# Layer-input normalisation: row sums taken from DVE's additions, squares on ACT, gain and shift vectors fetched after the first tile's rows, twenty wide products on PE

## The chip, the cores and the metric

The kernel runs on one core of a Trainium2 chip (trn2). The number that counts is the device time of one execution in microseconds; the median of three runs of the kernel before is 2159.62 us (2158.05 to 2159.68). Five engines work side by side and meet only at semaphores: PE (TensorE, matrix products and transposes), DVE (VectorE), ACT (ScalarE), POOL (GpSimd) and SP (SyncE, which only issues transfers here). Each engine takes its own instructions strictly in the order in which they are written: an instruction that waits holds everything behind it on that engine.

## The reference, cut to what matters

Two blocks are computed one after the other on 512 tokens of width 1024, in f32. The first is a hybrid layer that ends in a mixture of experts with two experts for each token. The second block begins with a layer normalisation and has two identical layers, each of which ends in a layer normalisation:

```
x = layer_norm_2(x, ln_in_g, ln_in_b)
for i in range(2):
    h = x @ w_in[i]                       # 1704 columns
    ... two attentions, first normalisation, gated feed-forward ...
    x = layer_norm_2(ALPHA * x + ffn + ple, ln2_g[i], ln2_b[i])

def layer_norm_2(x, g, b):                # eps 1e-5
    mu = x.mean(-1); var = square(x - mu).mean(-1)
    return (x - mu) * rsqrt(var + eps) * g + b
```

The change touches the normalisation at the head of the second block and the one that ends each of its two layers: three places, called here the entry, the join (end of layer 0, start of layer 1) and the tail (end of layer 1). It leaves alone the one in the middle of a layer.

## The kernel before, in words

The 512 tokens are four tiles (T = 4) of 128 rows. X[:, t] is the residual stream of tile t, 128 partitions by 1024 values. `bst` and `bag` hold statistics, `lrs` the reciprocal standard deviations, one column for each tile.

**Entry.** The experts scatter their rows to a buffer in device memory. When the last scatter is done, SP issues four loads of 1 MB (L826), one for each tile, into Yin[:, t, 0] and Yin[:, t, 1], the token's two expert rows; semaphore s_yin[t] tells of each. Behind them SP waits for b_free (PE's last expert product) and loads the gain and the shift, 512 KB each, broadcast to all partitions (L830, L831), then the first part of the layer's input weights (L838). ACT scales the second expert row of all four tiles, one after the other, each as its rows land (L1167, L1168). DVE does for each tile: first row times weight plus second row (L1707), times the gate (L1708), added to X (L1709), two halves of bn_stats (L1694), bn_aggr (L1696), which gives mean and variance, then (X - mean) * gain (L1700), a wait for the reciprocal deviation, and times that plus shift (L1702). POOL makes the reciprocal deviation by two instructions on 128x1 (L974 adds eps, L975 is the power -0.5). All of a tile is done before the next begins. Each finished tile adds one to layer_in.

**Layer loop.** ACT, DVE, PE, POOL and SP each run a loop over the two layers. PE begins a layer so, for each tile t: wait for layer_in, transpose the tile in two halves of four (`tile("xT", t)`, L2216), wait until ACT has copied both halves out of PSUM (`take_tile("xT", t)`, L1186), product with the first part of the weights (`project(t, 0)`, L2228, 296 columns), and after tile 1's also `project(0, 1)` (512 columns); then tiles 2 and 3. ACT's list in the loop begins with take_tile of tile 0, copy of its product (`take_in(0, 0)`, L1176), take_tile of tile 1, and so on.

**Layer end.** The down products of the feed-forward stand in eight PSUM banks, two halves for each tile. DVE adds each half to X (L1942), then does statistics, centring and scaling as at the entry, tile after tile, with POOL's two instructions between centring and scaling. After layer 1 SP stores each tile as layer_in tells of it.

The order around the change is written out by hand; no planner is involved. PE's order of accumulation banks comes from a table of uses that the change doesn't touch. A loop's body begins again by a jump on each engine.

## Time and profile before

| | us |
|---|---|
| median of three runs (2158.05 to 2159.68) | 2159.62 |
| the profiled execution, its own time | 2162.41 |
| its span in the trace | 2160.3 |
| PE busy | 1968.9 (91%) |
| DVE busy | 1124.6 (52%) |
| ACT busy | 725.5 (34%) |
| POOL busy | 149.1 (7%) |
| chain that ended last: PE / DVE | 78% / 13% of the span |

The span runs from the first to the last instruction of the trace; 2.1 us of the execution lie outside. "Busy" is the sum of an engine's instruction times. The chain that ended last is followed back from the last instruction, each step to what released it; its shares say what set the end of the kernel. A timeline row has the start in the span, the length, engine, line, operation, output and input by name and shape, the count of instructions that are merged in it, and in square brackets the idle time of the engine before it with what ended that. Most buffers of this kernel are views of one tensor, "arena", so lines tell them apart better than names do. In a name like L1702, 1702 is the line.

### The profile page before, as it was taken

What the parts mean: (1) busy time and instruction counts of PE and PEld (TensorE: products, weight loads), DVE (VectorE), ACT (ScalarE), POOL (GpSimd) and SP (SyncE); (2) the same over time, 40 slices, a digit from 0 to 9 for tenths busy, and PEclk for the clock granted to TensorE, in tenths of its full rate; (3) what the DMA queues carried; (4) which work ended last, traced back from release to release, by engine and by line L of the source; (5) the groups of instructions that cost most, each with busy time, mean ns of one, the idle gap of its engine ahead of it and who ended that gap; (6) DMA issues with size and microseconds to landing.
All of it is one profiled execution on the core that took longest, in us unless ns stands there. A gap on an engine that the chain in (4) does not pass through costs nothing.

```text
span 2160.3 us, 25297 instructions
## 1 busy us (share of the span) xinstructions
PE 1968.9 (91%) x8610; PEld 1397.3 (65%) x8614; DVE 1124.6 (52%) x1828; ACT 725.5 (34%) x1222; POOL 149.1 (7%) x157
## 2 busy tenths in 40 slices
PE   4997994799998698999999999999889999999995
PEld 2445644666665455655788887865566478888784
DVE  2787625688886788635222222367872522222235
ACT  2034421455554234533233332213353313333221
POOL 1000001133332100000000000010000000000001
PEclk9999996899999799999999999999999999999998
DMA  9162104699995700022033342250002103334220
GB/s 378 55 230 81 68 10 147 220 366 357 353 358 187 297 3 1 21 108 59 20 97 97 97 136 86 94 178 9 1 21 108 39 20 98 97 97 155 68 88 39
DMA packets 148060, 267.17 MB, mean 124 GB/s; under 512 B 11456, under 2 KB 108736, under 8 KB 134784
## 3 DMA queue, kind: packets, MB, share of 16 engines
q1 hardware_dynamic: 141776, 256.29, 33.6%
q0 software_dynamic: 6192, 9.70, 1.4%
q8 instruction: 51, 0.84, 0.2%
q14 instruction: 41, 0.34, 0.1%
HBM read 257.57 MB, written 20.97 MB: 129 GB/s over the span
## 4 chain that ended last, share of the span: by engine, by line
PE 78%; DVE 13%; issue 3%; ACT 2%; DMA 2%; POOL 1%; SPq 0%; DVEq 0%; ACTq 0%; POOLq 0%
PE bank L244 15%; PE bank L245 15%; PE bank L246 15%; PE bank L2343 5%; PE bank L2184 5%; PE bank L2228 5%; PE bank L2000 3%; DVE arena L1808 3%; PE bank L2089 2%; DVE arena L1807 2%; PE bank L1976 1%; PE bank L2315 1%; PE bank L2357 1%; DVE arena L1829 1%; DMA arena<-w_ada 1%
## 5 line engine op out<-in xcount | busy, mean ns | idle before, releaser
L244 PE MATMUL bank<-ht_hi,gate_up_hi 128*128 128x512 f32 x704 | 274.1, 389 | 2.8 <-ACT arena L1297 2.8
L245 PE MATMUL bank<-ht_lo,gate_up_hi 128*128 128x512 f32 x704 | 273.9, 389 | 0.0
L246 PE MATMUL bank<-ht_hi,gate_up_lo 128*128 128x512 f32 x704 | 273.9, 389 | 0.0
L2228 PE MATMUL bank<-arena 128*128 128x512 f32 (+3 forms) x640 | 194.9, 464 | 11.5 <-ACT arena L1186 6.4
L1623 DVE TENSOR_TENSOR expert_gate_up_lo<-expert_gate_up,expert_gate_up_hi 128x2048 fp32r<-128x2048 f32 x64 | 146.6, 2292 | 57.8 <-ACT expert_gate_up_hi L1113 55.2
L1884 DVE TENSOR_TENSOR arena<-arena,bank 128x512 f32 (+1 forms) x44 | 30.2, 687 | 272.0 <-ACT arena L1205 272.0
L2228 PEld LDWEIGHTS bank<-arena 128*128 128x128 f32 x640 | 114.7, 196 | 85.9 <-issue 64.3
L244 PEld LDWEIGHTS bank<-ht_hi,gate_up_hi 128*128 128x128 f32 x704 | 132.2, 188 | 31.2 <-issue 3.7
L246 PEld LDWEIGHTS bank<-ht_hi,gate_up_lo 128*128 128x128 f32 x704 | 132.2, 188 | 27.5
L245 PEld LDWEIGHTS bank<-ht_lo,gate_up_hi 128*128 128x128 f32 x704 | 132.2, 188 | 27.1
L1113 ACT CAST expert_gate_up_hi<-expert_gate_up 128x2048 fp32r<-128x2048 f32 x64 | 121.6, 1902 | 71.7 <-PE bank L246 71.6
L244 PE MATMUL bank<-down_hi,product_hi 128*128 128x512 f32 x352 | 138.2, 393 | 3.5 <-DVE arena L1884 3.5
L246 PE MATMUL bank<-down_hi,product_lo 128*128 128x512 f32 x352 | 138.1, 392 | 0.0
L245 PE MATMUL bank<-down_lo,product_hi 128*128 128x512 f32 x352 | 138.0, 392 | 0.0
L1878 DVE TENSOR_TENSOR gate_up_lo<-gate_up_whole,gate_up_hi 128x2048 fp32r<-128x2048 f32 x44 | 100.9, 2292 | 67.4 <-ACT gate_up_hi L1199 66.8
L1888 DVE TENSOR_TENSOR down_lo<-down_whole,down_hi 128x1024 fp32r<-128x1024 f32 x44 | 53.9, 1224 | 157.7 <-ACT product_hi L1213 157.7
L974 POOL TENSOR_SCALAR arena<-arena 128x1 f32<-128x1 f32 x20 | 23.1, 1157 | 1388.7 <-DVE arena L1696 1388.7
L2184 PE MATMUL bank<-arena 128*128 128x512 f32 x256 | 115.1, 592 | 0.7 <-ACT arena L1135 0.7
L2343 PE MATMUL bank<-arena 128*128 128x512 f32 x256 | 111.1, 593 | 1.7 <-ACT arena L1180 1.7
L244 PE MATMUL bank<-expert_gate_up_hi,window_hi 128*128 128x512 f32 x256 | 103.8, 405 | 2.8 <-DVE window_lo L1646 2.8
L1211 ACT CAST down_hi<-down_whole 128x1024 fp32r<-128x1024 f32 x44 | 46.1, 1048 | 164.1 <-PE bank L246 164.1
L245 PE MATMUL bank<-expert_gate_up_lo,window_hi 128*128 128x512 f32 x256 | 101.1, 395 | 0.0
(334 smaller groups left out, 3383.6 us busy)
## 6 DMA issues: line engine op xcount, KB each, us to landing
gate_up_whole<-w_gu SPq DMA_DIRECT2D x88, 512.0 KB, 5.1
expert_gate_up<-w_gate_e SPq DMA_DIRECT2D x32, 1024.0 KB, 6.9
expert_gate_up<-w_up_e SPq DMA_DIRECT2D x32, 1024.0 KB, 9.5
arena<-w_down_e SPq DMA_DIRECT2D x32, 1024.0 KB
down_whole<-w_down SPq DMA_DIRECT2D x44, 512.0 KB, 3.5
arena<-w_ada SPq DMA_DIRECT2D x5, 4096.0 KB, 20.6
arena<-w_in SPq DMA_DIRECT2D x4, 2048.0 KB, 16.0
arena<-w_o SPq DMA_DIRECT2D x2, 4096.0 KB, 13.0
```

The costliest lines, as they stand in the source:

```text
L244: pe.matmul(ps, xh, wh, start=start, stop=False)
L245: pe.matmul(ps, xh, wl, start=False, stop=False)
L246: return pe.matmul(ps, xl, wh, start=False, stop=stop)
L1113: act.copy(ring_hi[half], ring[s][:, :, 4 * half:4 * half + 4]).then_inc(m_whi, 1)
L1623: dve.tensor_tensor(ring_lo[s][:, :, c4], ring[s][:, :, c4], ring_hi[half].bitcast(F32), ALU.subtract).then_inc(m_wlo, 1)
L1808: own.link(dve.match_replace(sc, top8, sc, TAKEN))
L1878: dve.tensor_tensor(gu_lo[s], gu[s], gu_hi[s].bitcast(F32), ALU.subtract).then_inc(f_lo, 1)
L1888: dve.tensor_tensor(dn_lo[f % 2], w_dn[:, f % DN_SLOTS], dn_hi[f % 2].bitcast(F32), ALU.subtract)
L2000: ins = pe.matmul(ps[:], w_in[:, c, c0 + m * P:c0 + (m + 1) * P], HT[:, c], start=c == 0, stop=c == C8 - 1)
L2184: ins = pe.matmul(bank[4 + 2 * (s % 2) + half][:], AT[:, s % 2, c], ring_d[s % 2][:, c, 512 * half:512 * half + 512], start=c == 0, stop=c ...
L2228: ins = pe.matmul(ps[:, 0:b - a], HT[:, c, t * P:(t + 1) * P], w_in2[j][:, c], start=c == 0, stop=c == C8 - 1)
L2343: ins = pe.matmul(ps[:], HT[:, m, t * P:(t + 1) * P], w_o2[:, m, 512 * half:512 * half + 512], start=m == 0, stop=m == C8 - 1)
```

## The change

At the three places the statistics are no longer made by bn_stats and bn_aggr. The addition that completes X is a scalar_tensor_tensor with an accumulated row sum; a small DVE instruction turns the two half sums (at the entry one sum and a zero) into the negated mean; ACT computes the sum of (X - mean) squared with its own accumulator; POOL divides by 1024, adds eps and takes the power. Centring of a tile comes straight after its mean, into a scratch buffer instead of X, since ACT still reads X; the scaling of a tile is put behind the next tile's addition and mean. At the entry tile 0 is the exception: it is scaled at once, ahead of all work on tile 1. ACT's squares stand at the head of its layer loop: tiles 0 and 1 ahead of take_tile 0, tile 2 behind it, tile 3 behind take_in(0, 0); after the loop all four. POOL's instructions stand at the head of its layer loop and after it. SP waits for b_free earlier and issues the loads of gain and shift behind the rows of tile 0, ahead of the rows of tiles 1 to 3. PE issues 20 products of 128x512 bf16 into bank 0 once the rows of tile 0 have landed, ahead of its layer loop; nobody reads them.

```diff
 # SP
+            sp.wait_ge(b_free, 1)
             for t in range(T):
                 sp.dma_start(Yin[:, t], expert_rows[2 * t * P:2 * (t + 1) * P].rearrange("(p k) n -> p k n", k=2)).then_inc(s_yin[t], 16)
-            sp.wait_ge(b_free, 1)
-            sp.dma_start(lnin_g, i["ln_in_g_2"].partition_broadcast(P)).then_inc(s_lnin, 16)
-            sp.dma_start(lnin_b, i["ln_in_b_2"].partition_broadcast(P)).then_inc(s_lnin, 16)
+                if t == 0:
+                    sp.dma_start(lnin_g, i["ln_in_g_2"].partition_broadcast(P)).then_inc(s_lnin, 16)
+                    sp.dma_start(lnin_b, i["ln_in_b_2"].partition_broadcast(P)).then_inc(s_lnin, 16)
 # POOL: at the head of its layer loop, and once more after it
+            def input_rstd(t, l):
+                pool.wait_ge(s_var, l * T + t + 1)
+                apart(pool)
+                own.link(pool.tensor_scalar(lrs[:, t:t + 1], bag[:, t, 1:2], 1.0 / D, LN_EPS, ALU.mult, ALU.add))
+                pool.tensor_tensor(lrs[:, t:t + 1], lrs[:, t:t + 1], half_neg[:, 0:1], ALU.pow).then_inc(s_lnr, 1)
 # ACT
+            def squares(t, l):
+                act.wait_ge(s_mean, l * T + t + 1)
+                if t >= 2:
+                    act.wait_ge(s_var, l * T + t - 1)
+                act.activation(square_out[:, t % 2], X[:, t], ACT.Square, bias=bag[:, t, 0:1], accum_out=bag[:, t, 1:2]).then_inc(s_var, 1)
             with act.Fori(0, LAYERS) as l:
                 ...
+                squares(0, l)
+                squares(1, l)
                 for t in range(T):
                     take_tile("xT", t)
+                    if t == 0:
+                        squares(2, l)
                     take_in(t, 0)
+                    if t == 0:
+                        squares(3, l)
 ...
+            for t in range(T):
+                squares(t, LAYERS)
 # DVE
+            def mean(t):
+                own.settle()
+                dve.tensor_scalar(bag[:, t, 0:1], bst[:, t, 0, 0:1], bst[:, t, 0, 1:2], -1.0 / D, ALU.add, ALU.mult).then_inc(s_mean, 1)
+            def centre(t, l, scratch, gain):
+                dve.wait_ge(s_mean, l * T + t + 1)
+                own.link(dve.scalar_tensor_tensor(scratch, X[:, t], bag[:, t, 0:1], gain, ALU.add, ALU.mult))
+            def scale(t, l, scratch, shift):
+                dve.wait_ge(s_lnr, l * T + t + 1)
+                dve.scalar_tensor_tensor(X[:, t], scratch, lrs[:, t:t + 1], shift, ALU.mult, ALU.add).then_inc(layer_in, 1)
 # DVE, entry, for each tile behind the two unchanged instructions
-                own.link(dve.tensor_tensor(X[:, t], X[:, t], Yin[:, t, 0], ALU.add))
-                stats(t).then_inc(s_mean, 1)
-                dve.wait_ge(s_mean, t + 1)
-                dve.wait_ge(s_lnin, 32)
-                normalise(t, lnin_g, lnin_b, lambda: dve.wait_ge(s_lnr, t + 1)).then_inc(layer_in, 1)
+                if t > 1:
+                    scale(t - 1, 0, Yin[:, t - 1, 0], lnin_b)
+                own.mark(dve.scalar_tensor_tensor(X[:, t], X[:, t], 1.0, Yin[:, t, 0], ALU.mult, ALU.add, accum_out=bst[:, t, 0, 0:1]))
+                mean(t)
+                if t == 0:
+                    dve.wait_ge(s_lnin, 32)
+                centre(t, 0, Yin[:, t, 0], lnin_g)
+                if t == 0:
+                    scale(0, 0, Yin[:, 0, 0], lnin_b)
+            scale(T - 1, 0, Yin[:, T - 1, 0], lnin_b)
 # DVE, layer end, for each tile
-                        u2.free(dve.tensor_tensor(X[:, t, cs], X[:, t, cs], ps[:], ALU.add), ("dn", t, half))
+                        u2.free(dve.scalar_tensor_tensor(X[:, t, cs], X[:, t, cs], 1.0, ps[:], ALU.mult, ALU.add,
+                                                         accum_out=bst[:, t, 0, half:half + 1]), ("dn", t, half))
-                    y_est.inc(stats(t))
-                    y_est.wait(dve, l, t + 1)
-                    normalise(t, lnG, lnB, lambda: y_ers.wait(dve, l, t + 1)).then_inc(layer_in, 1)
+                    mean(t)
+                    if t:
+                        scale(t - 1, l + 1, centred[(t - 1) % 2], lnB)
+                    centre(t, l + 1, centred[t % 2], lnG)
+                scale(T - 1, l + 1, centred[(T - 1) % 2], lnB)
 # PE, ahead of its layer loop
+            pe.wait_ge(s_yin[0], 16)
+            for _ in range(WARM):      # WARM = 20
+                pe.matmul(bank[0][:], ident_b, chunk_mask.unsqueeze(1).broadcast_to([P, 4, P]), start=True, stop=True)
```

## Rows read from the trace of the kernel before

**Rows 1.** Chain that ended last, entry: start us, us, what held or worked.
```profile
702.14 13.25 DMA arena<-ln_in_b
718.23 1.98 PE bank L2216 x8
721.04 7.26 PE bank L2228 x16
729.99 11.13 PE bank L2228 x32
```
**Rows 2.** Timeline of ACT, entry.
```profile
704.47 1.15 ACT L1168 ACTIVATE arena<-arena 128x1024 f32<-128x1024 f32 x1 [8.35 <-DMA arena<-expert_rows]
...
711.95 1.15 ACT L1168 ACTIVATE arena<-arena 128x1024 f32<-128x1024 f32 x1 [1.34 <-DMA arena<-expert_rows]
...
728.78 1.07 ACT L1186 COPY arena<-bank 128x512 f32<-128x512 f32 x2
```
**Rows 3.** Timeline of DVE, entry: last step of tile 0, all of tile 1.
```profile
716.81 1.28 DVE L1702 SCALAR_TENSOR_TENSOR arena<-arena 128x1024 f32<-128x1024 f32 x1
718.01 1.28 DVE L1707 SCALAR_TENSOR_TENSOR arena<-arena 128x1024 f32<-128x1024 f32 x1
719.33 1.22 DVE L1708 TENSOR_TENSOR arena<-arena 128x1024 f32<-128x1024 f32 x1
720.58 1.23 DVE L1709 TENSOR_TENSOR arena<-arena 128x1024 f32<-128x1024 f32 x1
721.85 1.29 DVE L1694 BATCH_NORM_STATS2 arena<-arena 128x6 f32<-128x512 f32 x2
723.16 0.21 DVE L1696 BATCH_NORM_AGGREGATE arena<-arena 128x2 f32<-128x12 f32 x1
723.41 1.29 DVE L1700 SCALAR_TENSOR_TENSOR arena<-arena 128x1024 f32<-128x1024 f32 x1
725.54 1.28 DVE L1702 SCALAR_TENSOR_TENSOR arena<-arena 128x1024 f32<-128x1024 f32 x1 [0.85 <-POOL arena L975]
```
**Rows 4.** Accumulator read behind an ACT square elsewhere: groups; busy us, mean ns.
```profile
L997 ACT ACTIVATION_READ_ACCUMULATOR arena<-arena 128x1 f32 x4 | 0.7, 186 | 0.0
```
**Rows 5.** Timeline of POOL, entry: tile 0's first and second instruction, tile 1's first.
```profile
711.32 0.25 POOL L974 TENSOR_SCALAR arena<-arena 128x1 f32<-128x1 f32 x1 [13.30 <-DVE arena L1696]
711.66 0.58 POOL L975 TENSOR_TENSOR arena<-arena 128x1 f32<-128x1 f32 x1
723.58 1.20 POOL L974 TENSOR_SCALAR arena<-arena 128x1 f32<-128x1 f32 x1 [11.34 <-DVE arena L1696]
```
**Rows 6.** Stretches: length, busy us of five engines, granted PE clock, DMA share, GB/s.
```profile
699.00:700.00 1.00, 0.00 (x0) 0.00 (x0) 0.00 (x0) 0.00 (x0) 0.00 (x0) 0.93 0.05 16
700.00:701.00 1.00, 0.00 (x0) 0.00 (x0) 0.00 (x0) 0.00 (x0) 0.00 (x0) 0.50 0.41 66
...
1430.40:1431.20 0.80, 0.00 (x0) 0.01 (x1) 0.76 (x2) 0.57 (x2) 0.00 (x0) 0.50 1.06 388
```
**Rows 7.** Timeline of PE, join: tile 0's product, tile 2's product.
```profile
1431.20 7.17 PE L2228 MATMUL bank<-arena 128*128 128x296 f32 x16 [0.90 <-ACT arena L1186]
...
1452.82 4.25 PE L2228 MATMUL bank<-arena 128*128 128x296 f32 x16 [0.76 <-ACT arena L1186]
```
**Rows 8.** Chain that ended last, end of layer 0 and join.
```profile
1415.67 0.23 PE bank L244
...
1428.38 0.77 issue
```
**Rows 9.** Timeline of ACT, join: copies of tile 1's transposes.
```profile
1438.85 1.07 ACT L1186 COPY arena<-bank 128x512 f32<-128x512 f32 x2
```
**Rows 10.** Timeline of DVE, tail: first additions, last scaling.
```profile
2132.08 1.37 DVE L1942 TENSOR_TENSOR arena<-arena,bank 128x512 f32<-128x512 f32 x2 [2.86 <-PE bank L246]
...
2155.98 1.28 DVE L1702 SCALAR_TENSOR_TENSOR arena<-arena 128x1024 f32<-128x1024 f32 x1 [0.84 <-POOL arena L975]
```
**Rows 11.** Groups by line and shape: DVE scalar_tensor_tensor that reads PSUM, without accumulator.
```profile
L1897 DVE SCALAR_TENSOR_TENSOR arena<-arena,bank 128x512 f32<-128x512 f32 x16 | 10.8, 686 | 68.6 <-PE bank L2343 68.6
```

More of the change, by code:

```diff
@@ L71 @@
 FILLERS = 2
+WARM = 20
 PICKS_A, PICKS_B, PICKS_C = 18, 29, 29
@@ L518, in build @@
         lnin_b = at(o + D, D)
+        square_out = at(o + 2 * D, 2, D)
+        centred = [at(H0 + n * D, D) for n in range(2)]
         gu = [part(f"gate_up_whole{n}", o + n * 2 * D, 2, C8, P, dt=F32) for n in range(2)]
@@ L668, in build @@
         s_lnin = sem("ln_in_loaded")
-        s_mean = sem("ln_in_stats")
-        s_lnr = sem("ln_in_rstd")
+        s_mean = sem("layer_input_means")
+        s_lnr = sem("layer_input_rstd")
         a_free = sem("region_a_free")
@@ L696, in build @@
         y_ple = Sig("ple_done", 2 * T)
-        y_est = Sig("ln2_stats", T)
-        y_ers = Sig("ln2_rstd", T)
+        s_var = sem("layer_input_squares")
         y_dn = Sig("down_chunk_used", FC - 1)
@@ L975, in rstd_of @@
                 done(pool.tensor_tensor(lrs[:, t:t + 1], lrs[:, t:t + 1], half_neg[:, 0:1], ALU.pow))
-            for t in range(T):
-                rstd_of(t, lambda: pool.wait_ge(s_mean, t + 1), lambda ins: ins.then_inc(s_lnr, 1))
+            def input_rstd(t, l):
[3 more added lines that the diff above has]
+                pool.tensor_tensor(lrs[:, t:t + 1], lrs[:, t:t + 1], half_neg[:, 0:1], ALU.pow).then_inc(s_lnr, 1)
             with pool.Fori(0, LAYERS) as l:
                 own.restart()
+                for t in range(T):
+                    input_rstd(t, l)
                 y_kst.wait(pool, l, 1)
@@ L986, in _ @@
                     rstd_of(t, lambda: y_mst.wait(pool, l, t + 1), y_mrs.inc)
-                for t in range(T):
-                    rstd_of(t, lambda: y_est.wait(pool, l, t + 1), y_ers.inc)
+            own.settle()
+            for t in range(T):
+                input_rstd(t, LAYERS)
         @block.scalar
@@ L1313, in _ @@
                 own.settle()
+            for t in range(T):
+                squares(t, LAYERS)
         @block.vector
@@ L1702, in normalise @@
                 return dve.scalar_tensor_tensor(X[:, t], X[:, t], lrs[:, t:t + 1], shift, ALU.mult, ALU.add)
+            def mean(t):
+                own.settle()
+                dve.tensor_scalar(bag[:, t, 0:1], bst[:, t, 0, 0:1], bst[:, t, 0, 1:2], -1.0 / D, ALU.add, ALU.mult).then_inc(s_mean, 1)
[5 more added lines that the diff above has]
+                dve.scalar_tensor_tensor(X[:, t], scratch, lrs[:, t:t + 1], shift, ALU.mult, ALU.add).then_inc(layer_in, 1)
+            own.mark(dve.memset(bst[:, :, 0, 1:2], 0.0))
             for t in range(T):
```

## The prediction

> **What bounds the kernel now.** I read the page's chain first (PE 78%, DVE 13%), then the chain of waits around the three places that the diff touches, then each engine's timeline there.
>
> At the entry the chain holds on the shift vector: it lands at 715.4 and frees the centring of tile 0 [rows 1]. Tile 0 is scaled by 718.1 and PE starts at 718.23; from the product at 721.04 on, PE hardly waits: tile 1's product starts at 729.99 [rows 1], right behind PE's work on tile 0, though DVE had tile 1 ready at 726.8 [rows 3]. So here only the start of PE counts, not DVE's later pace. At the join DVE has tile 0 at 1428.38 and PE starts 0.77 us later [rows 8] (at the entry 0.14: 718.09 to 718.23), so PE's own jump to the loop's head already ends nearly last. At the tail all is DVE: 2132.08 to 2157.26, 25.2 us for four tiles [rows 10], then a store.
>
> **Entry.** *Transfers.* Rows of tile 0 reach ACT at 704.47, of tile 3 at 711.95 [rows 2]: 2.49 us for each MB. The vectors followed, at 715.4 [rows 1]. Now they go ahead of tiles 1 to 3; the six transfers carry the same bytes on one queue, so the last rows land when the last vector did: 715.4 (at 2.49 for all five MB 714.4; kept for the low end). SP's issues take some 0.5 us each and stay ahead of the data; the vectors themselves are in by about 708, before DVE's centring needs them at 709.9.
>
> *Who waits for that.* ACT's four scalings of expert rows stand ahead of its layer loop, and squares(0) is inside the loop. So the first square waits for the rows of tile 3: 715.4 + 1.15 = 716.6, though tile 0's mean is there at 709.9. A square is 1.15 (an ACT pass over 1024 with a scalar from a tensor) [rows 2] + 0.19 for the accumulator [rows 4] + 0.04 handoff = 1.38. POOL, with DVE idle, adds 0.2 handoff + 0.25 + 0.09 + 0.58 [rows 5] + 0.1 = 1.2. Tile 0 is therefore scaled from 719.2, not from 716.8 [rows 3]: 2.4 us later. DVE stands in front of it, as the scaling is written ahead of tile 1.
>
> *DVE from there.* Steps between starts in [rows 3]: scaling 1.20, weighted sum 1.32, gate 1.26, centring 1.31; addition as scalar_tensor_tensor 1.32 plus the accumulator's output, for which no row on DVE exists: between 0 and ACT's 0.19; I take 0.1. Mean 0.24, as the aggregate with its handoff (723.16 to 723.41). So: tile 1's mean 719.2 + 1.20 + 1.32 + 1.26 + 1.42 + 0.24 = 724.65.
>
> *The new waits on ACT.* squares(1) stands ahead of take_tile 0: ACT ends it at 726.0, copies 1.07 [rows 2], and PE starts tile 0's product at 727.3 instead of 721.04. It ends at 734.5 (7.26, at half clock). squares(3) stands ahead of take_tile 1 and needs tile 3's mean. On DVE: centring 1 to 725.95; tile 2's two steps to 728.5; scaling 1 needs POOL: its first instruction ran 0.25 with DVE idle and 1.20 under a centring, ending 0.08 after it [rows 5, 3]. I take it that each of POOL's two is held by the DVE instruction in progress: 727.35 and 729.1, DVE waits 0.7; scaling, addition, mean of tile 2: 732.05. The same again (centring 1.31, steps 2.58, wait 0.7, scaling 1.20, addition 1.42, mean 0.24): tile 3's mean at 739.5; without the holds 738.1. Then square 1.38, copies 1.07, 0.25 to PE: tile 1's product starts at 742.2 instead of 729.99 [rows 1], **12.2 us later**.
>
> *Clock.* PE's transposes of tile 1 end at about 735.5 (now they lie between 728.30 and ACT's copies) [rows 1, 2], then it stands 6.7 us. After the last expert product, at 695.5, the granted clock was 0.93 in 699 to 700 and 0.50 from 700: it fell 4.4 us after the work stopped [rows 6]. So I expect half clock at 742, and a product of 296 columns that starts at half clock took 7.17, one at full clock 4.25 [rows 7]: **+2.9**. The 20 products run from 704.5, when PE has nothing else: they hold nobody. They end by 714 at the latest by my estimate (20 times 0.46, twice the 0.23 from one 512-wide product to the next at full clock [rows 8]), over 6 us before tile 0 is there, so the clock is down again: worth 0. If it were up, tile 0's product would gain 2.9, but tile 1's start, held by ACT, would not move.
>
> After tile 3 the projections run on PE and DVE's head rotations wait for ACT's copies, so nothing later absorbs the shift. Entry: **+15.1**, bounds +10.0 (early rows, no holds, 0.19 less for each small step, clock kept) and +16.
>
> **Join.** DVE: the two additions of a tile are as long as the plain ones (0.69 each) [rows 10, 11], the mean saves the bn_stats, but the scaling of tile 0 now follows tile 1's additions and mean. From the first addition to that scaling: now 1.40 + 3.69 (721.85 to 725.54) [rows 3] = 5.09, after 1.57 + 0.24 + 1.31 + 1.53 + 0.24 = 4.89. At most 0.2 earlier, and PE's jump hides it: 0. Then squares(3) stands between take_in(0, 0) and take_tile 1, which PE awaits (1438.85) [rows 9]: **+1.4**, the square's whole length. squares(2) falls into tile 0's product. Tile 3's scaling comes at 1442, long before PE wants it. Whether the longer stop costs the clock is open: at 1430.4 it was at 0.50 after a stop of 2.4 us and 1.2 us of transposes [rows 6]; here it would be 1.1 us of transposes and a stop of 2.2. If so, +2.9 more. ACT has nothing to do between its last copy for the down products and the join, so its jump is hidden.
>
> **Tail.** After: from 2132.08 first additions 1.37 + 0.2, mean 0.24, centring 1.31, additions 1.53, mean 0.24: 2137.0. Twice (scaling 1.20, centring 1.31, additions 1.53, mean 0.24 = 4.28): 2145.5. Scaling 2 and centring 3 to 2148.0. squares(3) ends 2146.9, POOL's first is held by that centring to 2148.1, its second ends 2148.8; scaling 3 from 2148.9 against 2155.98 [rows 10]: **-7.0**. With no accumulator cost and no hold -8.5; with 0.19 each -6.3. The store behind it is unchanged.
>
> The Trainium skill (SBUF — State Buffer, "SBUF: two separate sides") has a DVE instruction block GpSimd's reads only with two inputs in SBUF. The held rows above agree (1.20 against 0.25, and the centring has two). By that rule the additions from PSUM hold nobody; if they did, tile 0's scaling in the join and the tail would come some 0.3 us later. No row decides it, and the sum changes by less than its bounds.
>
> **Sum.** 15.1 + 1.4 - 7.0 = +9.5. The profiled execution took 2162.41, 2.8 above the median: 2171.9 there, **2169 us** for the median. Its own range is 2166 to 2171.5 (60%).
>
> **Rivals.**
> - *The clock stays up while PE stands before tile 1* (12%): 2169 - 2.9 = 2166. For it: one fall was seen after 4.4 us, and the stop here is 6.7 at my dearest; against it: that is well beyond.
> - *The clock falls at the join too* (12%): 2172. For it the 0.50 at 1430.4.
> - *The sum with accumulator on two SBUF inputs costs a second pass* (4%): three of the entry's additions (tile 0's is hidden) times 1.28: +3.8, 2173. No row shows such an instruction; that a scalar_tensor_tensor without it takes 1.28 [rows 3] speaks for one pass. The Trainium skill (Vector Engine (DVE) Microarchitecture Reference, "Points that are easy to get wrong") says that this form halves its rate with two such sources as none is left for the accumulator.
> - *The entry's delay is much smaller than worked out* (6%): holds absent, rows early, ACT's waits partly met; entry +6 to +10, sum within 4.3 of nothing, about 2162.
> - *Faster: the squares of tiles 0 and 1 aren't held by the landing of tile 3's rows* (6%). Place: ACT between the rows' scaling and the loop. If squares(0) ran at 710, tile 0 would be scaled by 713.5 and DVE would be ahead of PE from then on; PE would start its product when the first weights land, about 718.4 (1.2 MB behind 715.4), 2.6 early, and 2.9 more with the clock held up: -5.5 + 1.4 - 7 = -11, 2148.5. It decides by whether the first square starts before 711. The written order of ACT speaks against it, and that order is plain. That the diff doesn't do what it says would look the same in size: statistics as before, 2159.6.
>
> **Chances.** This kernel's measurement tells 0.2%, 4.3 us, from no change. The forecast and its three dearer or cheaper neighbours hold 88%, of which 3 may still end within 4.3 us by their bounds; the small delay is within. Faster 0.06, within 0.2% 0.09, slower 0.85. The range takes in the two clock cases, the accumulator's, and part of the small-delay case: 2163 to 2174.
>
> **What would show it.** In the new trace: ACT's first square right behind the fourth scaling at about 716.6; tile 0's transposes from 720.5 (718.2 if wrong); ACT's copies of tile 1 at about 741, waited for by PE, with the clock at 0.50; last scaling of the tail some 7 us closer to the last product; a POOL instruction ending with the DVE centring beside it. I am wrong if PE's product of tile 1 starts before 738, or if something behind it was already waiting for something else than PE.

## The result and the profile after

The changed kernel takes 2168.65 us (median of 6 runs, 2163.26 to 2175.7); beside it on the same chip the kernel before takes 2159.65 (median of 6, 2157.1 to 2161.97). The ratio is 1.0039, with a 95% interval of 1.0024 to 1.0055: 9 us slower, between 5 and 12. The forecast was 2169.

The two profiled executions differ by less: 2163.26 us (span 2161.1) against 2162.41. So the comparison has to be made stretch by stretch, and its sums don't have to meet the medians. Line 1 of the page of the changed kernel (busy time, share of the span, instructions):

```profile
PE 1975.7 (91%) x8634; PEld 1399.3 (65%) x8634; DVE 1109.7 (51%) x1825; ACT 739.2 (34%) x1246; POOL 145.6 (7%) x157
```

It says nothing on the question, since all of it happens in some 80 us at three places. The page's chain of waits is of no help either: in this trace it is not followed beyond the tail and puts 0% on every engine. The timelines are what to read. First ACT at the entry (start, length, engine, line, operation, idle time before it and what ended that):

```profile
698.85 1.15 ACT L1177 ACTIVATE arena<-arena 128x1024 f32<-128x1024 f32 x1 [8.45 <-DMA arena<-expert_rows]
705.01 1.15 ACT L1177 ACTIVATE arena<-arena 128x1024 f32<-128x1024 f32 x1 [5.01 <-DMA arena<-expert_rows]
...
710.02 1.15 ACT L1177 ACTIVATE arena<-arena 128x1024 f32<-128x1024 f32 x1 [1.38 <-DMA arena<-expert_rows]
711.08 1.13 ACT L1185 ACTIVATE arena<-arena 128x1024 f32<-128x1024 f32 x1
...
718.76 1.15 ACT L1185 ACTIVATE arena<-arena 128x1024 f32<-128x1024 f32 x1 [6.46 <-DVE arena L1731]
...
719.91 1.05 ACT L1202 COPY arena<-bank 128x512 f32<-128x512 f32 x2
...
732.94 1.15 ACT L1185 ACTIVATE arena<-arena 128x1024 f32<-128x1024 f32 x1 [5.07 <-DVE arena L1731]
...
734.09 1.05 ACT L1202 COPY arena<-bank 128x512 f32<-128x512 f32 x2
```

L1177 is the scaling of the expert's rows, L1185 a square, L1202 the copies that PE's product waits for. The first square starts when the fourth scaling ends. Each pair of copies stands right behind a square that waited for a mean from DVE: the copies of tile 0 behind the square of tile 1, those of tile 1 behind the square of tile 3. What PE makes of it:

```profile
698.88 7.38 PE L2259 MATMUL bank<-arena 128*128 128x512 bf16 x20 [9.09 <-DMA arena<-expert_rows]
714.89 1.96 PE L2266 MATMUL bank<-arena 128*128 128x128 f32 x8 [8.63 <-DVE arena L1741]
721.19 6.24 PE L2278 MATMUL bank<-arena 128*128 128x296 f32 x16 [4.33 <-ACT arena L1202]
727.27 1.04 PE L2266 MATMUL bank<-arena 128*128 128x128 f32 x8
735.27 12.90 PE L2278 MATMUL bank<-arena 128*128 128x296 f32 x32 [6.96 <-ACT arena L1202]
```

PE stands 4.33 us before tile 0's product and 6.96 before tile 1's, both times for ACT, and the second product takes 12.90 us. The windows behind that (window, its length, then for PE, PEld, DVE, ACT and POOL the busy time and instructions; the granted clock; DMA share; GB/s):

```profile
704.00:711.00 7.00, 2.26 (x9) 0.76 (x7) 1.47 (x2) 3.27 (x3) 0.00 (x0) 0.95 1.01 407
...
712.00:713.00 1.00, 0.00 (x0) 0.00 (x0) 0.00 (x0) 0.30 (x2) 0.40 (x2) 0.50 0.54 155
...
731.00:732.00 1.00, 0.00 (x0) 0.00 (x0) 1.00 (x2) 0.00 (x0) 0.00 (x0) 1.00 0.44 133
...
733.00:735.20 2.20, 0.00 (x0) 0.00 (x0) 1.23 (x1) 2.14 (x4) 0.74 (x2) 0.50 0.00 0
```

The 20 wide products ran from 698.88 to 706.26. The clock rose behind their first part (0.95 from 704 to 711), and by 712 it was back at 0.50, the lower level, 1.2 GHz, before tile 0 came. It was full again during tile 0's product and at 0.50 once more when tile 1's began.

What POOL and DVE do between the means:

```profile
717.25 1.22 DVE L1751 SCALAR_TENSOR_TENSOR arena<-arena 128x1024 f32<-128x1024 f32 x1
718.40 0.08 DVE L1751 DVE_READ_ACCUMULATOR arena<-arena 128x1 f32 x1
718.52 0.21 DVE L1731 TENSOR_SCALAR arena<-arena 128x1 f32<-128x1 f32 x1
...
723.15 1.28 DVE L1741 SCALAR_TENSOR_TENSOR arena<-arena 128x1024 f32<-128x1024 f32 x1 [0.52 <-POOL arena L983]
```

```profile
712.51 0.19 POOL L982 TENSOR_SCALAR arena<-arena 128x1 f32<-128x1 f32 x1 [20.20 <-ACT arena L1185]
...
720.20 1.22 POOL L982 TENSOR_SCALAR arena<-arena 128x1 f32<-128x1 f32 x1 [6.84 <-ACT arena L1185]
721.51 1.54 POOL L983 TENSOR_TENSOR arena<-arena 128x1 f32<-128x1 f32 x1
```

L1751 is the new addition with its row sum; the sum costs 0.08 us. POOL's pair takes 0.85 us for tile 0, beside an idle DVE, and 2.9 for tile 1, beside a busy one, and DVE waits 0.52 for it.

The join on PE:

```profile
1436.00 1.15 PE L2266 MATMUL bank<-arena 128*128 128x128 f32 x8 [2.37 <-issue]
1438.04 1.51 PE L2278 MATMUL bank<-arena 128*128 128x296 f32 x5 [0.89 <-ACT arena L1202]
1441.91 4.70 PE L2278 MATMUL bank<-arena 128*128 128x296 f32 x11 [2.36 <-issue]
...
1449.28 11.12 PE L2278 MATMUL bank<-arena 128*128 128x296 f32 x32 [1.78 <-ACT arena L1202]
```

```profile
1439.50:1442.00 2.50, 0.14 (x2) 0.09 (x1) 2.27 (x7) 0.00 (x0) 1.20 (x2) 1.00 1.03 380
1442.00:1443.00 1.00, 1.00 (x3) 0.69 (x4) 1.00 (x2) 0.00 (x0) 0.00 (x0) 0.52 1.15 324
```

A record is one matmul in the trace. Tile 0's product starts at full clock, stops after 5 of its 16 records for 2.36 us that the profile puts down to issue, and goes on at half clock (0.52 from 1442, the windows behind it).

And the tail, DVE and POOL:

```profile
2140.68 0.69 DVE L1986 SCALAR_TENSOR_TENSOR arena<-arena,bank 128x512 f32<-128x512 f32 x1 [2.86 <-PE bank L247]
...
2156.80 1.29 DVE L1741 SCALAR_TENSOR_TENSOR arena<-arena 128x1024 f32<-128x1024 f32 x1 [0.79 <-POOL arena L983]
```

```profile
2155.09 0.97 POOL L982 TENSOR_SCALAR arena<-arena 128x1 f32<-128x1 f32 x1 [2.53 <-ACT arena L1185]
```

From the first addition to the end of the last scaling it is 17.41 us, where [rows 10] have 25.18.

To compare executions whose expert stage ends at different times, I cut every trace at the same events: **y0**, the start of ACT's first scaling of the expert's rows; **t0** and **t1**, the starts of the 296-column products of tiles 0 and 1; the end of tile 1's; the last down product of the first layer; and the same in the join. All in us:

```
                 y0     y0->t0 ->t1  ->t1 end | layer 0 | join ->t0 ->t1  ->t1 end | layer 1 | tail  | end
before           704.47 16.57  25.52 36.64    | 685.22  |  4.87     13.72 24.84    | 680.91  | 25.18 | 2157.26
changed          698.85 22.34  36.42 49.32    | 685.07  |  4.80     16.04 27.16    | 680.28  | 17.41 | 2158.09
changed, again   704.83 21.98  36.06 49.16    | 685.13  |  4.52     15.48 26.60    | 679.19  | 17.39 | 2162.30
```

"layer 0" is the stretch from the end of tile 1's product to the last down product of that layer, "layer 1" the same up to the tail. The changed kernel loses 12.7 at the entry and 2.3 at the join and gets 7.8 back in the tail: +7.2; in the second trace 12.5, 1.8 and 7.8: +6.5. That the first of them ends only 0.8 later than before is the expert stage, which ended 5.6 us sooner in that execution. Nothing in that stage was changed, and in the second trace y0 is 704.83. SP's earlier wait for b_free holds nothing: the rows' loads are issued 4.3 us behind PE's last expert product, 4.2 before.

### The profile page after: what moved, and what is told of

The parts are those of the page before. It is cut to its first block and busy times, and to the rows that moved or that the text cites. A ratio compares the mean times of both kernels' runs of the same rounds, so it can differ in the third digit from the quotient of the medians.

```text
span 2161.1 us, 25367 instructions
## 1 busy us (share of the span) xinstructions
PE 1975.7 (91%) x8634; PEld 1399.3 (65%) x8634; DVE 1109.7 (51%) x1825; ACT 739.2 (34%) x1246; POOL 145.6 (7%) x157
## 5 line engine op out<-in xcount | busy, mean ns | idle before, releaser
L247 PE MATMUL bank<-expert_gate_up_hi,window_lo 128*128 128x512 f32 x256 | 100.5, 393 | 0.0
```

The source lines that it names most:

```text
L247: return pe.matmul(ps, xl, wh, start=False, stop=stop)
```

## The experiments

Besides the repeats, each run moves one part. All medians are beside runs of the kernel before in the same set.

**1. The changed kernel once more.**

> The changed kernel once more, for a second trace of it and a second set of times. Theory: its 9 us over the kernel before are the entry (from ACT's first scaling of rows to the start of tile 1's product 36.4 us against 25.5, and the product itself 1.8 longer at half clock: +12.7), the join (+2.3) and the tail (-7.8); the 5.6 us by which the expert stage ended sooner in the first trace are chance and will differ in this one. So: 2166 to 2171 again, the three stretches within 0.5 us of the first trace except for the clock's phase (up to 3 us) and for a gap of 2.36 us inside tile 0's product at the join, of which I do not know whether it is systematic. Rival: the change itself moves the expert stage (other code layout): then it ends some 5 us sooner here too, and the three stretches must lose more than I read.

2167.49 us (9 runs, 2165.57 to 2172.72), ratio 1.0045 [1.0028, 1.0061]. The stretches are those of the table: the entry's loss repeats within 0.2 us, the stage ahead of it doesn't.

**2. The square of tile 3 moved behind the input product of tile 1.** One instruction of ACT changes its place in the loop.

```
                     take_in(t, 0)
-                    if t == 0:
+                    if t == 1:
                         squares(3, l)
```

> One instruction of ACT moved in its list at the head of the layer loop: the square of tile 3 stands behind the copy of tile 1's product instead of ahead of the copies of tile 1's transposes. Theory (ACT's list holds PE): at the entry tile 1's product starts 29 to 31 us after the first scaling of rows instead of 36.4, the clock does not fall before it, the join loses 1 us less: 8 to 10 us faster than the changed kernel, about 2160. Rival (DVE's pace or POOL's holds set the entry, tile 1 being ready late): at most 1 us faster. Rival (the half clock is the loss, not the wait): 2 to 3 us faster.

PE in the entry (ACT's first scaling was at 702.98):

```profile
724.93 6.28 PE L2278 MATMUL bank<-arena 128*128 128x296 f32 x16 [4.33 <-ACT arena L1202]
...
732.89 11.12 PE L2278 MATMUL bank<-arena 128*128 128x296 f32 x32 [0.80 <-ACT arena L1202]
```

Tile 0's product is where it was, 21.95 behind y0. Tile 1's comes at 29.91 instead of 36.42 (29.87 in a second run), and PE's wait for the copies falls from 6.96 to 0.80. It ends at 41.03 instead of 49.32: **8.3 of the 12.7 us at the entry were this one square's place.** At the join the expected 1 us didn't come. PE waits 0.80 for the copies there instead of 1.78, but tile 0's product runs at half clock with a stop of 0.97 (0.69 in the second run), and the join ends at 27.24 and 26.73 against 27.16 and 26.60. As a time it is 2166.12 us, 1.0034 [1.0017, 1.0051], and in a second set 2164.06, 1.0019 [1.0001, 1.0037]: 1.4 and 3.4 us less than experiment 1, where the stretches gained 8 and 8 to 10 were expected. On that, experiment 9.

**3. Each square behind the copies of the tile before.**

```
                 squares(0, l)
-                squares(1, l)
                 for t in range(T):
                     take_tile("xT", t)
-                    if t == 0:
-                        squares(2, l)
+                    if t < 2:
+                        squares(t + 1, l)
                     take_in(t, 0)
-                    if t == 0:
+                    if t == 1:
                         squares(3, l)
```

> As the last one, and the squares of tiles 1 and 2 also behind PE's copies (tile 1's behind the copies of tile 0's transposes, tile 2's behind those of tile 1's). Theory: tile 0's product starts some 3 us sooner at the entry (19.3 us after the first scaling instead of 22.3), tile 1's about 28: 10 to 13 us faster than the changed kernel, about 2157. At the join tiles 2 and 3 are scaled later (up to 1455 on the clock of the first trace) and PE does not wait. Rival (DVE's pace): no further gain over the kernel with only tile 3's square moved. Rival: the later scaling of tiles 2 and 3 makes PE wait at the join: 2 to 4 us worse than theory there.

2158.35 us, ratio 0.9992 [0.9976, 1.0007]: no difference from before. PE, with y0 at 706.10:

```profile
721.85 1.97 PE L2265 MATMUL bank<-arena 128*128 128x128 f32 x8 [8.36 <-DVE arena L1740]
724.67 6.41 PE L2277 MATMUL bank<-arena 128*128 128x296 f32 x16 [0.85 <-ACT arena L1202]
731.45 1.16 PE L2265 MATMUL bank<-arena 128*128 128x128 f32 x8 [0.37 <-DVE arena L1740]
733.40 11.12 PE L2277 MATMUL bank<-arena 128*128 128x296 f32 x32 [0.79 <-ACT arena L1202]
```

Of the waits for copies 0.85 and 0.79 us are left, as before the change: tile 0's product at 18.57, tile 1's at 27.30, its end at 38.42 (before: 36.64). What is left of the entry's 12.7 us is 1.8, from the late start of tile 0. The order of three squares on ACT made the other 10.9. The join ends at 25.89, 1.0 later than before, with a stop of 2.10 us in tile 0's product.

**4. In addition the first square ahead of the later tiles' rows.**

```
             for t in range(T):
                 act.wait_ge(s_yin[t], 16)
                 act.activation(Yin[:, t, 1], Yin[:, t, 1], ACT.Copy, scale=wts[:, t, 1:2]).then_inc(s_w1, 1)
+                if t == 0:
+                    squares(0, 0)
...
-                squares(0, l)
...
                 own.settle()
-            for t in range(T):
+                squares(0, l + 1)
+            for t in range(1, T):
                 squares(t, LAYERS)
```

(and the loop's head as in experiment 3)

> As the last one, and tile 0's square out of the loop's head: at the entry directly behind the scaling of tile 0's rows, in the layers at the end of the loop's body. Theory: the landing of tile 3's rows no longer holds tile 0. It is scaled by about 9.5 us after the first scaling of rows instead of 15.9; the first product then waits for its weights (about 14 us, behind all the rows). Entry 2 to 5 us better than the kernel before; with the join at 0 to +1 and the tail at -7.8: 9 to 13 us faster than the kernel before, about 2149. Rival (the landing of the last rows does not matter): as the last kernel. Rival (first weights land later than I reckon, and set the start): 2154 to 2156.

2153.52 us, ratio 0.9977 [0.9961, 0.9992]; a second set:

> The kernel with tile 0's square out of the loop's head once more, for a second trace and more times, and for comparison with the next one on the same chip. As before: tile 0's product 14.9 us after the first scaling of rows, tile 1's 23.0, tail 17.4; 2149 to 2154.

2156.05, 0.9983 [0.9968, 0.9998]. The first version that is faster than before, though by 5.0 and 3.7 us where 9 to 13 were expected; its three stretches together gained 10 in both traces. ACT and PE of the first:

```profile
697.69 1.15 ACT L1184 ACTIVATE arena<-arena 128x1024 f32<-128x1024 f32 x1 [8.44 <-DMA arena<-expert_rows]
703.05 1.16 ACT L1180 ACTIVATE arena<-arena 128x1024 f32<-128x1024 f32 x1 [4.21 <-DVE arena L1732]
```

```profile
706.88 1.15 PE L2267 MATMUL bank<-arena 128*128 128x128 f32 x8 [1.87 <-DVE arena L1742]
712.58 6.47 PE L2279 MATMUL bank<-arena 128*128 128x296 f32 x16 [4.54 <-DMA arena<-w_in]
...
720.72 11.12 PE L2279 MATMUL bank<-arena 128*128 128x296 f32 x32 [0.80 <-ACT arena L1204]
```

The square starts 5.4 us behind y0 instead of 12.2, and the transposes are at 9.2 instead of 16.0. Now the weights of the product are what is late: PE waits 4.54 for w_in. Tile 0's product starts at 14.89, tile 1's at 23.03 (14.92 and 23.13 in the second set), 2.5 us ahead of before. This is the "faster" rival of the forecast, with the order it needed; it put that at 2148.5.

**5. The vectors fetched behind all rows, as before the change.**

```
-                if t == 0:
+                if t == T - 1:
                     sp.dma_start(lnin_g, i["ln_in_g_2"].partition_broadcast(P)).then_inc(s_lnin, 16)
                     sp.dma_start(lnin_b, i["ln_in_b_2"].partition_broadcast(P)).then_inc(s_lnin, 16)
```

> The changed kernel with the loads of gain and shift behind all four tiles' rows again. Theory (ACT's first square waits for tile 3's rows, which the vectors delay): rows of tile 3 reach ACT 7.5 us after those of tile 0 instead of 11.0; then tile 0 is held by the vectors at about 11, centred, and scaled from 12.3 after the first scaling of rows instead of 14.6. Tile 0's product starts 20.0 after it (22.2 in the two traces of the changed kernel), tile 1's 34.1 (36.2): 2.3 us faster. Rival (fetching the vectors sooner helps, as tile 0 needs them first): slower by up to 3 us, tile 1's product at 37 or later.

```profile
700.67 1.15 ACT L1177 ACTIVATE arena<-arena 128x1024 f32<-128x1024 f32 x1 [8.51 <-DMA arena<-expert_rows]
...
708.17 1.15 ACT L1177 ACTIVATE arena<-arena 128x1024 f32<-128x1024 f32 x1 [1.33 <-DMA arena<-expert_rows]
709.22 1.14 ACT L1185 ACTIVATE arena<-arena 128x1024 f32<-128x1024 f32 x1
```

```profile
711.57 1.28 DVE L1736 SCALAR_TENSOR_TENSOR arena<-arena 128x1024 f32<-128x1024 f32 x1 [5.58 <-DMA arena<-ln_in_b]
```

```profile
734.69 13.89 PE L2278 MATMUL bank<-arena 128*128 128x296 f32 x32 [5.95 <-ACT arena L1202]
```

The rows of tile 3 and the first square come 3.7 us sooner behind y0 (8.55 against 12.23), as there are no vectors ahead of them; then DVE waits for the shift vector. Tile 0's product is at 19.97 instead of 22.34 and 21.98, tile 1's at 34.02 instead of 36.42 and 36.06. **With the first square behind all rows, fetching the vectors sooner delays both products by 2.0 to 2.4 us.** Less of it is left when tile 1's product ends, at 47.91 against 49.32 and 49.16, as that product runs longer at half clock here (13.89 against 12.90 and 13.10). The time went the other way: 2170.69 (four runs), 1.0058 [1.0043, 1.0073]. A second set:

> The kernel with the vectors loaded last, once more. Its entry was 1.3 us shorter than the changed kernel's (tile 1's product began 2.2 us sooner), its median 2 to 3 us longer. Theory: entry 34.0 to the start of tile 1's product again; the total goes with the clock in the attention stages: where it falls less than the 17 us of the first trace, the total is 2162 to 2167. Rival: the total is 2170 again at a clock that falls as in the changed kernel.

2164.87, 1.0027 [1.0016, 1.0038]; tile 0's product at 20.00, tile 1's at 34.05, its end at 48.03. The two starts repeat within 0.03 us and the medians differ by 5.8. So the delay is shown at PE, and no gain in time from fetching the vectors last is.

**6. Without the 20 wide products** (and without PE's wait for tile 0's rows ahead of them).

> The changed kernel without the 20 wide products. Theory: they hold nobody at the entry; what they leave is a clock phase: tile 0's product, at half clock, took 6.2 and 6.4 us behind them, 7.3 without them in the kernel before. So at most +1 us at tile 0, hidden behind ACT's wait for tile 3's mean, and tile 1's product starts at 36.2 as before: 0 +- 0.3 at the entry. At the join all kernels with the products show a gap of 2 us inside tile 0's product with no release behind it, the kernel before shows none; if it comes from where PE's code lies (the products lengthen PE's program ahead of the loop), it is gone or elsewhere here, and the join is 14.7 from the last down product to tile 1's product instead of 15.5 to 16; if it comes from the traffic beside it, it stays.

2164.1, 1.0029 [1.0011, 1.0048], against 1.0045 with them: not told apart. Entry: tile 0's product at 22.20, tile 1's at 36.28, its end at 48.86. That is 0.1 to 0.5 sooner than in the first trace with the products, and between 0.2 later and 0.3 sooner than in the second, so for the entry they are worth nothing. The join is another matter:

```profile
1442.04 1.18 PE L2263 MATMUL bank<-arena 128*128 128x128 f32 x8 [2.31 <-issue]
1444.09 7.10 PE L2275 MATMUL bank<-arena 128*128 128x296 f32 x16 [0.87 <-ACT arena L1202]
```

The product, here at half clock from the start, is one piece, and the transposes behind it start 6.93 us after it. In the changed kernel it starts at full clock, stops (2.36; 2.08 in the repeat), and the transposes come 8.41 us after its start (8.13). The join ends at 25.64 instead of 27.16 and 26.60. The DMA engines beside it are as busy as there (share 1.04 to 1.12 during the product's first 5 us), so the expectation's other guess, that the stop comes from the traffic, is not borne out.

**7. Experiment 4 without the 20 products.**

> The same without the 20 wide products. Theory: here they could count, since tile 0's product starts 7.5 us after their end; but in the trace the clock had fallen again at about 710.6, before it, and its product took 6.5 us. Without them it starts at the same 14.9 and takes up to 7.3: 0 to +0.8 at the entry. Rival (they do keep the clock up in the transposes and shorten the cold phase): +1 to +3. If the gap at the join is one of code layout it goes here too, and the two about cancel: 2149 to 2155 in all.

2150.77, 0.9963 [0.995, 0.9976]; a second set:

> The best kernel so far (tile 0's square out of the loop's head, the others behind PE's copies, no wide products) with more runs. 2149 to 2154, 6 to 10 us under the kernel before; entry 33.9, join 23 to 25, tail 17.4.

2150.73, 0.9958 [0.9944, 0.9973]. The best of all, 8 to 9 us below before, and the two sets agree. PE at its entry (y0 703.90):

```profile
713.09 1.96 PE L2264 MATMUL bank<-arena 128*128 128x128 f32 x8 [18.29 <-DVE arena L1742]
718.55 6.52 PE L2276 MATMUL bank<-arena 128*128 128x296 f32 x16 [3.49 <-DMA arena<-w_in]
```

The transposes run at half clock without the products ahead of them (1.96 against 1.15), but they have 3.49 us to spare before the weights, so it costs nothing. Against experiment 4 (whose join stops for 0.21 us in its first trace and not in the second) the entry is 0.2 to 0.3 us shorter (33.91 and 33.96 against 34.15 and 34.25), and the join ends at 23.20 and 24.66 against 24.98 and 24.89. The medians differ by 2.8 and 5.3 us, with intervals that overlap in both sets.

**8. The kernel before, against itself,** to learn how far a trace's stretches and a ratio repeat.

> The kernel before once more, for a second trace. Theory: entry, join and tail are the same to 0.5 us (36.6 from the first scaling of rows to the end of tile 1's product, 24.8 from the last down product to the end of tile 1's product, 25.2 from the first addition to the last scaling); the two stretches between them, 685 and 681 us, move with how often the granted clock falls in the attention stage, which cost 5 us of clock in one trace and 17 in another. So the total may differ by several us and the three stretches not. Rival: the stretches between are steady for one kernel and only the changed ones vary.

0.9996 [0.9983, 1.0009]; y0 703.71, tile 1's product ending at 36.49 (36.64), layer 0 685.27 (685.22), join 24.73 (24.84), layer 1 681.40 (680.91), tail 25.19 (25.18).

**9. Experiment 2 again, for the time that did not follow the stretch.**

> The kernel with tile 3's square moved behind the copy of tile 1's product, once more. Its entry was 8.2 us shorter than the changed kernel's (41.0 against 49.2), but its median only 1.4 us less. Theory: the entry is 41.0 again, and the rest of the gain was lost to clock falls in the attention stages (10 and 7 us of clock, against 5 and 4 to 5 in the changed kernel's traces), by chance or by phase; a median of 2160 to 2166. Rival: tile 3's later scaling costs something fixed behind the entry; then the stretch after the entry is again over 687 with a clock that falls no more than elsewhere.

Time and stretches are given under experiment 2. What the traces say of the rest is in the stretches "layer 0" and "layer 1", which no edit touches, beside the clock lost in the attention stage (the sum over windows of 20 us of the window times one less the granted clock):

```
                        layer 0  lost   | layer 1  lost
before                  685.22    6.8   | 680.91    7.0
before, again           685.27    6.8   | 681.40    6.8
changed                 685.07    5.2   | 680.28    5.4
changed, again          685.13    5.4   | 679.19    3.6
tile 3's square late    687.48   10.2   | 682.18    7.0
  the same, again       684.64    5.4   | 686.31   12.2
squares behind          688.98   12.2   | 681.48    7.0
vectors last            692.24   17.2   | 682.23    7.0
  the same, again       684.60    5.4   | 681.04    6.8
no products             689.85   12.2   | 688.24   17.2
first square out        685.22    7.2   | 679.64    5.4
  the same, again       685.51    7.0   | 685.14   13.8
  without products      684.51    5.4   | 684.53   12.2
  without, again        685.26    7.2   | 680.79    7.2
```

Two windows of 120 us, from some 80 us behind tile 1's product, of the run with the vectors last and of the changed kernel:

```profile
829.00:949.00 120.00, 106.48 (x741) 83.72 (x742) 77.00 (x204) 64.16 (x215) 0.00 (x0) 0.88 0.03 10
```

```profile
828.00:948.00 120.00, 104.13 (x769) 80.31 (x768) 77.38 (x205) 66.94 (x222) 0.00 (x0) 0.96 0.05 17
```

In the slower one the granted clock is 0.88 against 0.96, and PE gets 28 fewer matmuls done in the same time though it is busy for longer. The same kernel shows 692.24 in one execution and 684.60 in the next. So an execution of any of these kernels gains or loses up to some 8 us in each layer by how often the clock falls in its attention stage. That hits the medians too. Entry, join and tail together against before, from the traces, and the difference of the medians from the ratios, in us:

```
                           changed  again | exp. 2  again | exp. 3 | exp. 4  again | exp. 5  again | exp. 6 | exp. 7  again
three stretches              +7.2   +6.5  |  -1.0   -1.5  |  -4.9  | -10.1  -10.0  |  +4.3   +6.5  |  +5.2  | -12.2  -10.6
medians (ratio x 2159.4)     +8.4   +9.7  |  +7.3   +4.1  |  -1.7  |  -5.0   -3.7  | +12.5   +5.8  |  +6.3  |  -8.0   -9.1
```

The order of the two rows is nearly the same, and in 11 of 12 comparisons the medians stand above the stretches, by 4 us on average and by up to 8. Most of that average comes from which executions were profiled: both of the kernel before are 2.8 and 2.7 us above its median (2162.41 against 2159.62, 2161.95 against 2159.29), while the twelve of changed kernels lie up to 12 us off theirs, but on average only 0.2. The other 1 us is in the traces: on average layer 0 and layer 1 are 1.3 and 1.4 us longer with the changed kernels, and y0 comes 1.9 us sooner.

For experiment 2 the gap is wider, 8.3 and 5.6 us. The trace of its second run speaks against a fixed cost behind the entry: layer 0 takes 684.64 there. The granted clock of the timed runs speaks for the clock: it is 0.9611 on average in the 22 runs of experiment 2 and 0.9636 in the 15 of the changed kernel (each mean is uncertain by 0.0006). Times the span, that is some 5 us more of clock lost, and within the sets of experiment 2 a microsecond of lost clock goes with 0.7 us of time. So by estimate some 4 of the 8 us that experiment 2 gained over the changed kernel were lost to the clock. Whether this order makes falls of the clock likelier, and how, stays open.

## Why the prediction was right

The time, 2169 forecast and 2168.65 measured, is closer than its terms deserve. Step by step:

- **The first square waits for the rows of tile 3: right.** Behind y0 these rows were forecast at 10.93 and came at 11.17 (the fourth scaling, 710.02); the first square is back to back with that scaling; tile 0's scaling by DVE was forecast at 14.73 and came at 14.63. Experiments 4 and 5 take away one half of the cause each: with the square ahead of the later rows tile 0 is scaled 6.9 us sooner (705.47 with y0 at 697.69), and with the vectors behind the rows the square starts 3.7 sooner, of which 2.0 to 2.4 are left at the start of PE's products.
- **squares(1) ahead of the copies of tile 0: right.** Forecast 22.8 behind y0 for its product, measured 22.34 and 21.98. Experiment 3 gives back 3.4 to 3.8.
- **squares(3) ahead of the copies of tile 1: right, and the dearest of all.** Forecast 12.2 us later than before (37.7 behind y0), measured 10.9 and 10.5. Of these, 6.5 in the first trace are this square's alone: experiment 2 undoes it and returns the product to 29.9, within its expected 29 to 31. The rest comes down from tile 0. The 1.3 too much in the forecast is in small terms: the square held ACT's queue for 1.15 and not 1.38; the sum's read on DVE takes 0.08 and lies almost wholly beside its addition (1.27 from the addition's start to that of the mean, for which I had 1.42); DVE waited 0.52 for POOL, not 0.7.
- **Clock: right in place, too dear in size.** It is at 0.50 when tile 1's product starts, as forecast, and at full from 739: 3.7 us at half clock, where half of the work is lost, are 1.8 us, and the product with what follows it takes 12.90 against 11.12. The 2.9 was the difference of [rows 7], whose slow product ran at half clock for 5.8 us. The term took the whole of a slow product where it had to ask how long the clock would stay down. That varies: in the five traces with this wait the product takes 12.58 (experiment 6), 12.90, 13.10, 13.89 and 13.98 (experiment 5), so up to 2.9 longer.
- **The 20 products worth 0: right at the entry, wrong as a whole.** The clock rose and fell again before tile 0, as forecast. What the sum lacks is the join. There tile 0's product stops at full clock for 2.36, 2.08 and, in experiment 3, 2.10 us, put down to issue, and goes on 8.1 to 8.7 us behind the last down product. At half clock PE is through its first five records some 7.4 to 7.6 us behind that product, and the two traces of experiment 2 and the second of experiment 5 then stop for 0.97, 0.69 and 0.76. The first of experiment 4 is there at 8.2 and stops for 0.21; the two that are slower still (8.3 and 8.4) don't stop. So whether it stops or not, PE goes past the fifth record at 8.1 to 8.7 in all nine traces with the products. In the five traces without them, two of the kernel before included, it is there at 7.5 to 8.1 (taking 2.83 us for five records at half clock, as in experiment 2) and goes on without a stop. So the stop comes with the 20 products, or with PE's wait ahead of them, which left in the same edit; that a product at full clock would pass without them is likely by this, but no trace has it.
- **Entry: +15.1 forecast, +12.7 and +12.5 measured,** within the bounds of 10 to 16.
- **Join: +1.4 forecast, +2.3 and +1.8 measured,** by other terms. The additions, sum and scaling of tile 0 hide behind PE's jump as said (4.80 and 4.52 against 4.87). The square ahead of tile 1's copies costs 1.0, not 1.4: PE waits 1.78 for them and not 0.79, as the accumulator's read runs beside the next copy and its handoff is free. The other 1.4 is tile 0's product with its stop, 8.41 us from start to the transposes behind it, where before has 7.01 (1431.20 to 1438.21): it starts at full clock, but stops, and the clock falls when it goes on, so the full clock gains nothing. The forecast's rival, half clock for tile 1's product here too, didn't come (11.12).
- **Tail: -7.0 forecast, -7.8 measured, in all twelve traces of changed kernels 17.4 us.** POOL's first instruction was held by the centring (0.97 against 0.19), the second not at all (0.55), and the sum's read was nearly free: between the forecast and its bound of -8.5.
- **The sum: +9.5 forecast, +7.2 and +6.5 measured.** The entry's 2.4 to 2.6 too much outweighs the join's 0.4 to 0.9 too little and the tail's 0.8 too little in gain. The medians differ by 9.0 and 8.3. So two errors met: terms too dear by 2.3 to 3.0 us, and 1.8 us of the medians (1.2 and 3.2 by the ratios) above the stretches, which lie outside what the forecast reckoned with (see experiment 9). The forecast's place and direction were earned; that it came within 0.4 us was luck; the ratio's interval, 5 to 12 us, holds either sum.

On the blocking of POOL the two kinds of DVE instruction are told apart now. At the join and in the tail POOL's first instruction of tile 0 ran beside an addition that reads PSUM:

```profile
1431.97 0.69 DVE L1986 SCALAR_TENSOR_TENSOR arena<-arena,bank 128x512 f32<-128x512 f32 x1
```

```profile
1432.00 0.19 POOL L982 TENSOR_SCALAR arena<-arena 128x1 f32<-128x1 f32 x1 [421.10 <-ACT arena L1185]
```

It took 0.19, as beside an idle DVE, and 0.97 or 1.22 beside instructions with two inputs in SBUF. The rule of the Trainium skill (SBUF — State Buffer, "SBUF: two separate sides") that the forecast weighed, that of these two only the latter block GpSimd's reads, agrees with this. (The page names a second case, DVE's two-port modes, which the forecast left out; no run here tests it.)

The rival of a second pass for the sum is refuted: L1751 takes 1.22 us, as long as before, and its sum 0.08. The rule of the Trainium skill behind it (Vector Engine (DVE) Microarchitecture Reference, "Points that are easy to get wrong"), that such a form halves its rate, is not what the trace shows; the measurement decides.

## What to carry to other kernels

When statistics move to another engine, what they cost is set by where they stand in that engine's queue, not by their length: a square of 1.1 us ahead of the copies that PE waits for cost 8 us, as it waited itself for a tile that nobody else needed yet. Put such an instruction behind what the bounding engine waits for, and check what stands ahead of it at the loop's first pass; fetching data sooner can delay the start (here by 2.0 to 2.4 us) if it holds up rows that the first instruction in the queue waits for. Where runs scatter by more than the effect, compare stretches between the same events in two traces of each kernel: here the entry's repeat within 0.4 us while medians of the same kernel differ by up to 6. Ask too how far the profiled execution lies from its kernel's median, since a sum of stretches doesn't show that.

## What the runs showed of the hardware

- The read of a row sum that DVE accumulates costs 0.08 us and starts before its instruction ends; ACT's takes 0.19 and overlaps the next instruction by 0.1.
- A run of products at full clock can stop for 2.1 to 2.4 us with nothing but issue named, some 6 us behind the last down product and the jump to the loop's head (in three traces; four more stop for 0.2 to 1.0), and the clock is at half soon behind it. Without the 20 products ahead of the loop none of five traces has the stop, with the same transfers beside it, which suggests that it depends on where the loop's code lies; that cause is argued, no run moved the code alone.
- DVE's own jump to the loop's head shows 2.13 and 1.93 us of issue in the two traces of the kernel before and 6.7 to 7.3 in the twelve of changed kernels, where it now lies beside the 4 MB load of the output weights (that the load is the reason isn't tested):

```profile
1457.48 0.17 DVE L1766 TENSOR_SCALAR arena<-arena 128x8 f32<-128x8 f32 x1 [6.88 <-issue]
```

  It cost nothing here, as DVE waited 3.47 us for ACT again behind it.
- The granted clock of PE's attention stage is no property of a kernel: the same program lost 5.4 or 17.2 us of clock in one stage in two executions, and was 7.6 us longer there with the latter.
